# Block on eight cores: query weights loaded in parts, own columns modulated first, maxima by one matmul, turned denominators, second-norm columns moved, output from two queues

### What is the reference?

```python
mod = silu(c) @ ada_w + ada_b                 # six rows of 1024
sh1, sc1, g1, sh2, sc2, g2 = split(mod, 6)
h = rms_norm(x) * (1 + sc1) + sh1
q, k, v, o, gates = split(h @ w_in)           # 4 heads, 128 for q and k, 256 for v
gates = 15 * tanh((gates + b_if) / 15)
log_i, f_pre = split(gates); log_f = log_sigmoid(f_pre)
# mLSTM: running sums of log_f, running maxima of the decay, weighted scores, then
#   num / max(|den|, exp(-m))
hc = rms_norm(heads) * norm_w
x = x + g1 * ((hc * sigmoid(o)) @ w_out)
h = rms_norm(x) * (1 + sc2) + sh2
x = x + g2 * ((silu(h @ w_gate) * (h @ w_up)) @ w_down)
out = rms_norm(x) * final_norm_w
```

### What does the change do?

- The second piece of the query weights (tiles 4 to 7) is loaded in three parts: tiles 4 and 5 ahead of the last two blocks of modulation weights, tiles 6 and 7 singly behind the last block. The queries of tile 7 stand ahead of its gates.
- The modulation of a tile is two instructions: the first 256 columns, which hold the core's own rows, and the other 896. Queries wait for the first alone.
- `c` is loaded behind the fourth slot, and its SiLU comes after the squares. The small loads (biases, mask) go through GpSimd's queue after slot 1 has landed, and all count on one semaphore.
- `row_columns` spread the maxima of four heads with 8 matmuls; now VectorE writes them beside zeros (two new steps) and one matmul with ones spreads them.
- The denominators are turned by four transposes of two rows instead of four matmuls with one column.
- The columns of the second norm's scale are made behind the output projection with those of the shift, ahead of the transposes; the second half of the last gate row comes behind the transposes. One addition makes both.
- The transposes of the last group's activations stand between the halves of the down product of the group before; its weights are split earlier.
- The second half of the output leaves through ScalarE's queue.

```diff
--- before
+++ after
@@ -77,13 +77,18 @@
 NREST = 3 * KD
-ROWS_STEPS = 14
+ROWS_STEPS = 16
...
 GATES_WITH = {2: (0,), 3: (1, 2), 4: (3,), 5: (4,), 6: (5,), 7: (6,)}
-Q_WITH = {3: (0, 1), 4: (2,), 5: (3,), 7: (4,)}
+Q_WITH = {3: (0, 1), 4: (2,), 5: (3,), 6: (4,), 7: (5, 6)}
...
+LAST_QUERIES = ((0, 2), (2, 3), (3, 4))
+OWN_COLS = 2 * P
...
+FEW = 16 * (2 * NQUAD + 3)
@@ -186,6 +191,7 @@
         PS = at("PS", [P, HALF], SM + 1024)
+        MH = at("MH", [P, 2, NH, BLK], SM + 1024)
         gt = at("gates_tanh", [P, CHUNK], SM + 1024)
@@ -288,7 +295,15 @@
         def wait_raw(eng, i):
-            eng.wait_ge(it_in[i % NSEM], 16 * (i // NSEM + 1))
+            eng.wait_ge(it_in[i % NSEM], 16 * (i // NSEM + (i % NSEM != WQ + 1)))
...
+        def wait_query_weights(eng, k):
...
+            if k < 4:
+                wait_raw(eng, WQ)
+            for part, (first, end) in enumerate(LAST_QUERIES):
+                if first <= k - 4 < end:
+                    eng.wait_ge(lq_in[part], 16)
@@ -354,16 +369,25 @@
-            sp.dma_start(craw[:], c_col).then_inc(c_in, 16)
+            def last_queries(part):
...
+                ks = slice(LAST_QUERIES[part][0] * HALF, LAST_QUERIES[part][1] * HALF)
+                sp.dma_start(raws[WQ + 1][:, ks], stream[WQ + 1][:, ks]).then_inc(lq_in[part], 16)
...
             for s in range(NSLOT):
                 sp.dma_start(xn[:, s, :], x[s]).then_inc(x_in[s], 16)
+                if s == 3:
+                    sp.dma_start(craw[:], c_col).then_inc(c_in, 16)
             first(0)
...
                     load(WQ)
-            load(WQ + 1)
+                if k == 5:
+                    last_queries(0)
+            last_queries(1)
+            last_queries(2)
             for i in range(WK, WV):
@@ -376,8 +400,6 @@
                 load(i)
-            sp.wait_ge(e_out_act, 1)
-            sp.dma_start(out[:, HALF:D], xf[:]).then_inc(out_done, 16)
             sp.wait_ge(e_out, 1)
@@ -395,19 +417,21 @@
                                     pattern=[[-QUAD, NQUAD]], channel_multiplier=1).then_inc(const_ok, 1)
+            pool.wait_ge(x_in[1], 16)
+            pool.dma_start(b1[:], ada_first_b).then_inc(few_in, 16)
+            pool.dma_start(brow[:], ada_rest_b[0:2, :].rearrange("m (d p) -> (m d) p", p=P)).then_inc(few_in, 16)
             for j in range(NQUAD):
...
                     r = QUAD * j + (1 - m) * NH
-                    pool.dma_start(bcol[r:r + NH, :], b_if[m * NH:(m + 1) * NH, :]).then_inc(bif_in, 16)
-            pool.dma_start(V[0:NH, :], chain_mask.to_broadcast([NH, NA + NB])).then_inc(mask_in, 16)
-            pool.dma_start(brow[:], ada_rest_b[0:2, :].rearrange("m (d p) -> (m d) p", p=P)).then_inc(br_in, 16)
+                    pool.dma_start(bcol[r:r + NH, :], b_if[m * NH:(m + 1) * NH, :]).then_inc(few_in, 16)
+            pool.dma_start(V[0:NH, :], chain_mask.to_broadcast([NH, NA + NB])).then_inc(few_in, 16)
...
                 nc.gpsimd.tensor_copy(wgc[:, :, (1 - m) * NH:(2 - m) * NH], wg_raw[:, :, m * QUAD:m * QUAD + NH]).then_inc(wgc_ok, 1)
-            pool.wait_ge(mask_in, 16)
+            pool.wait_ge(few_in, FEW)
             nc.gpsimd.tensor_scalar(slot_at[0:1, :], V[0:1, P:(len(MIXED) + 1) * P:P], float(CH), None, ALU.mult).then_inc(slot_ok, 1)
@@ -415,7 +439,7 @@
                 pool.wait_ge(ar_zero, m + 1)
-                pool.dma_start(acc[2 + m][0:1, :], ada_rest_b[2 + m:3 + m, :]).then_inc(ab_in[m], 16)
+                pool.dma_start(acc[2 + m][0:1, :], ada_rest_b[2 + m:3 + m, :]).then_inc(ab_in, 16)
@@ -444,9 +468,6 @@
         def _(act):
-            act.dma_start(b1[:], ada_first_b).then_inc(b1_in, 16)
-            act.wait_ge(c_in, 16)
-            nc.scalar.activation(cact[:], craw[:], ACT.Silu).then_inc(c_act, 1)
             act.wait_ge(set_ok, 3)
@@ -475,15 +496,22 @@
                     keep_xT(s - 2)
+            act.wait_ge(c_in, 16)
+            nc.scalar.activation(cact[:], craw[:], ACT.Silu).then_inc(c_act, 1)
             keep_xT(NSLOT - 2)
             keep_xT(NSLOT - 1)
...
+            def modulate(k, cols, done):
+                nc.scalar.activation(xT[:, k, cols], xT[:, k, cols], ACT.Identity, scale=mod1[:, 2 * k:2 * k + 1],
+                                     bias=mod1[:, 2 * k + 1:2 * k + 2]).then_inc(done, 1)
...
             for k in range(KD):
...
                 act.wait_ge(mod1_ok, k + 1)
-                nc.scalar.activation(xT[:, k, :], xT[:, k, :], ACT.Identity, scale=mod1[:, 2 * k:2 * k + 1],
-                                     bias=mod1[:, 2 * k + 1:2 * k + 2]).then_inc(m_x, 1)
+                modulate(k, slice(0, OWN_COLS), m_own)
+                modulate(k, slice(OWN_COLS, NP), m_x)
@@ -572,7 +600,7 @@
             nc.scalar.activation(sd[:, 9:10], ms[:, 11:12], ACT.Sqrt, bias=mb[:, 0:1], scale=1.0 / D).then_inc(n2_sd, 1)
-            act.wait_ge(md_ok, 2)
+            act.wait_ge(md_ok, 1)
@@ -599,14 +627,12 @@
                     high_up_to(up_item(g + 1, 1))
-                else:
-                    high_up_to(down_item(g))
                 silu(g)
...
                         nc.scalar.copy(g2b[:, j * HALF:(j + 1) * HALF], B[G2_BANK[j]][:]).then_inc(g2_ok, 1)
-                high_up_to(down_item(g))
+                high_up_to(down_item(g + 1) if g == NG - 2 else down_item(g))
                 act_high(g)
@@ -624,6 +650,8 @@
             nc.scalar.activation(xf[:], xf[:], ACT.Copy, scale=rstd[:, 10:11]).then_inc(e_out_act, 1)
+            act.wait_ge(e_out_act, 1)
+            act.dma_start(out[:, HALF:D], xf[:]).then_inc(out_done, 16)
@@ -662,7 +690,7 @@
                 if r == 0:
-                    dve.wait_ge(ab_in[m - 2], 16)
+                    dve.wait_ge(ab_in, 32)
                 dve.wait_ge(ar_ok, n)
@@ -672,9 +700,6 @@
-            dve.wait_ge(b1_in, 16)
-            scale1 = b1[:].rearrange("p (k m) -> p k m", m=2)[:, :, 0:1]
-            nc.vector.tensor_scalar(scale1, scale1, 1.0, None, ALU.add).then_inc(b1_ok, 1)
             dve.wait_ge(const_ok, 5)
@@ -694,11 +719,14 @@
                     keep_xT(s - 1)
+            keep_xT(NSLOT - 1)
+            dve.wait_ge(few_in, FEW)
+            scale1 = b1[:].rearrange("p (k m) -> p k m", m=2)[:, :, 0:1]
+            nc.vector.tensor_scalar(scale1, scale1, 1.0, None, ALU.add).then_inc(b1_ok, 1)
             dve.wait_ge(b1_ok, 1)
-            keep_xT(NSLOT - 1)
             keep_rows(0)
             mod_cols(0)
-            dve.wait_ge(bif_in, 32 * NQUAD)
+            dve.wait_ge(few_in, FEW)
             nc.vector.tensor_scalar(bcol15[:], bcol[:], 1.0 / CAP, None, ALU.mult).then_inc(small_ok, 1)
@@ -711,7 +739,7 @@
             dve.wait_ge(g_act, 2 + NQUAD)
-            dve.wait_ge(mask_in, 16)
+            dve.wait_ge(few_in, FEW)
             A, Bc = slice(0, NA), slice(NA, NA + NB)
@@ -746,6 +774,10 @@
                                                     M[0:NH, NA + NB - BLK:NA + NB], ALU.mult, ALU.subtract))
+            for ch in range(2):
+                o = (NA + NB - BLK, 0)[ch]
+                n = step(nc.vector.tensor_tensor(MH[0:NH, ch], M[0:NH, o:o + BLK].unsqueeze(1).to_broadcast([NH, NH, BLK]),
+                                                 ident[0:NH, 0:NH].unsqueeze(2).to_broadcast([NH, NH, BLK]), ALU.mult))
             assert n == ROWS_STEPS
@@ -788,9 +820,6 @@
                 sum_slots(n)
-            dve.wait_ge(b1_ok, 2)
-            dve.wait_ge(md_mm, 1)
-            nc.vector.tensor_tensor(mod2[:, 0:KD], B[MOD2_BANK[0]][:, 0:KD], b2[:, 0:KD], ALU.add).then_inc(md_ok, 1)
             add_rests(len(rest_left) - KD)
@@ -814,8 +843,8 @@
             dve.wait_ge(thr_ok, 1)
-            nc.vector.tensor_scalar(rden[:], B[DEN_BANK][:, 0:NH], -1.0, None, ALU.mult).then_inc(den_ok, 1)
-            nc.vector.tensor_tensor(den[:], B[DEN_BANK][:, 0:NH], thr[:], ALU.max).then_inc(den_ok, 1)
+            nc.vector.tensor_scalar(rden[:], B[DEN_BANK][:, 0:2 * NH:2], -1.0, None, ALU.mult).then_inc(den_ok, 1)
+            nc.vector.tensor_tensor(den[:], B[DEN_BANK][:, 0:2 * NH:2], thr[:], ALU.max).then_inc(den_ok, 1)
             dve.wait_ge(den_ok, 2)
@@ -878,8 +907,9 @@
                 nc.vector.tensor_scalar(xn2[:, cols], x1[:, cols], rstd[:, 9:10], None, ALU.mult).then_inc(n2_ok, 1)
+            dve.wait_ge(b1_ok, 2)
             dve.wait_ge(md_mm, 2)
-            nc.vector.tensor_tensor(mod2[:, KD:2 * KD], B[MOD2_BANK[1]][:, 0:KD], b2[:, KD:2 * KD], ALU.add).then_inc(md_ok, 1)
+            nc.vector.tensor_tensor(mod2[:], B[MOD2_BANK][:, 0:2 * KD], b2[:], ALU.add).then_inc(md_ok, 1)
@@ -898,12 +928,13 @@
             for g in range(NG):
-                low_up_to(up_item(g + 1, 1) if g + 1 < NG else down_item(g))
+                if g + 1 < NG:
+                    low_up_to(up_item(g + 1, 1))
                 dve.wait_ge(sg_ok, g + 1)
...
                 nc.vector.tensor_tensor(act32[g % 2][:], sg[g % 2][:], B[g % 2][:, DV:2 * DV], ALU.mult).then_inc(act_ok, 1)
-                low_up_to(down_item(g))
```

(45 more changed lines are left out.)

### What does the profiler show before the change?

One profiled execution on the slowest core, in us unless ns is written; L12 is line 12 of the kernel. 1 busy time (PEld: TensorE's weight loads), 2 busy tenths in 40 slices (PEclk: granted clock), 3 DMA queues, 4 the chain that ended last, 5 costly groups with the idle time before them and its releaser, 6 DMA issues.

```text
span 296.9 us, 3687 instructions; the slowest of 8 cores (284.3 to 296.9 us)
## 1 busy us (share of the span) xinstructions
PE 268.9 (91%) x1384; PEld 217.0 (73%) x1384; DVE 198.5 (67%) x256; ACT 143.4 (48%) x186; POOL 17.3 (6%) x41
## 2 busy tenths in 40 slices
PE   0677788899999999999999998999999999999980
PEld 0564555884578889888888776888888888888860
DVE  0686111296717899899773497797679766976644
ACT  5694614950311102466002667768555865577333
POOL 8002000200400010010000000000000000000000
PEclk9979999999799999999999999888888888888886
DMA  7999999999999999999489999999999999900001
GB/s 171 301 344 338 344 341 334 343 342 311 321 332 324 322 333 342 347 338 306 161 262 328 327 338 323 308 357 331 339 341 343 353 286 327 332 32 0 0 0 71
DMA packets 15233, 83.82 MB, mean 282 GB/s; under 512 B 2380, under 2 KB 2540, under 8 KB 7408
## 3 DMA queue, kind: packets, MB, share of 16 engines
q1 hardware_dynamic: 14112, 81.95, 82.9%
q0 software_dynamic: 960, 1.63, 2.2%
q10 hardware_dynamic: 144, 0.01, 0.0%
HBM read 83.04 MB, written 0.52 MB: 281 GB/s over the span
## 4 chain that ended last, share of the span: by engine, by line
PE 79%; DMA 11%; SPq 6%; DVE 1%; issue 1%; ACT 1%; ACTq 0%
PE B L931 39%; DMA raw<-stream 11%; PE B L1089 11%; PE B L1064 10%; PE B L1036 5%; PE B L1112 5%; SPq L342 3%; PE B L1027 3%; SPq L359 2%; PE B L987 1%; PE B L1133 1%; PE B L1083 1%; PE B L1191 1%; SPq L339 1%; PE B L1053 1%
## 5 line engine op out<-in xcount | busy, mean ns | idle before, releaser
L639 DVE TENSOR_TENSOR low<-raw,high 128x2048 fp32r<-128x2048 f32 x37 | 83.7, 2286 | 15.9 <-ACT high L456 15.9
L456 ACT CAST high<-raw 128x2048 fp32r<-128x2048 f32 x37 | 69.5, 1910 | 13.9 <-PE B L1064 9.2
L931 PE MATMUL B<-high,h2H 128*128 128x512 f32 x88 | 38.9, 442 | 1.1 <-DVE h2L L886 1.1
L931 PE MATMUL B<-low,h2H 128*128 128x512 f32 x88 | 37.8, 429 | 0.0
L931 PE MATMUL B<-high,h2L 128*128 128x512 f32 x88 | 37.8, 429 | 0.0
L1089 PE MATMUL B<-PT,xn 128*128 128x256 f32 x144 | 31.5, 380 | 0.0
L1064 PE MATMUL B<-U,xT 128*128 128x256 f32 (+1 forms) x144 | 31.2, 379 | 0.0
L1064 PEld LDWEIGHTS B<-U,xT 128*128 128x128 f32 x144 | 27.4, 190 | 4.1 <-issue 0.5
L1089 PEld LDWEIGHTS B<-PT,xn 128*128 128x128 f32 x144 | 27.3, 190 | 4.1 <-issue 0.5
L667 DVE SCALAR_TENSOR_TENSOR acc<-rest,cact,acc 128x1024 f32<-128x1024 f32 x22 | 28.2, 1280 | 1.7 <-DVE acc L667 0.5
L942 PE MATMUL B<-ident,xn 128*128 128x128 f32 x72 | 12.8, 337 | 12.7 <-DVE xn L694 12.6
(11 more groups left out here) (174 smaller groups left out, 353.3 us busy)
## 6 DMA issues: line engine op xcount, KB each, us to landing
raw<-stream SPq DMA_DIRECT2D x49, 1024.0 KB, 19.5
rest<-ada_rest SPq DMA_DIRECT2D x24, 512.0 KB, 19.1
ada<-ada_first SPq DMA_DIRECT2D x8, 1024.0 KB, 25.2
xn<-x SPq DMA_DIRECT2D x9, 512.0 KB, 12.0
gate<-ada_gates SPq DMA_DIRECT2D x4, 1024.0 KB, 12.0
nwb<-norm_w POOLq DMA_DIRECT2D x1, 512.0 KB, 9.3
x_own<-x POOLq DMA_DIRECT2D x2, 256.0 KB, 9.6
fwb<-final_w POOLq DMA_DIRECT2D x1, 512.0 KB, 11.3
```

The source lines that it names most:

```text
L456: nc.scalar.copy(highs[i][:], raws[i][:]).then_inc(w_H, 1)
L639: nc.vector.tensor_tensor(lows[i][:], raws[i][:], highs[i][:].bitcast(F32), ALU.subtract).then_inc(w_L, 1)
L931: ins = nc.tensor.matmul(out_ap, lhs[a], rhs[b], start=first and i == 0, stop=last and i == 2, skip_group_check=True)
```

### How long did it take before?

| | |
|---|---|
| time, median of 3 runs (us) | 316.45 (315.07 to 317.61) |
| span of the profiled execution, slowest core (us) | 296.9 |
| spans of all cores (us) | 284.3 to 296.9 |
| granted clock, cores 0 to 3, median | 0.982 |
| granted clock, cores 4 to 7, median | 0.942 |
| TensorE matmul, busy share | 91% |
| VectorE, busy share | 67% |
| ScalarE, busy share | 48% |
| chain that ended last: PE, DMA | 79%, 11% |
| bytes moved, mean rate | 83.82 MB, 282 GB/s |
| 20.4 to 52.0 us: TensorE busy, DMA rate | 24.81 us, 341 GB/s |
| 57.3 to 83.2 us: TensorE busy | 25.87 of 25.90 us |
| 83.2 to 148.0 us: TensorE busy | 64.80 of 64.80 us |
| 182.0 to 290.0 us: TensorE busy | 106.66 of 108.00 us |

### What happened to the run time?

The edit cost 1.1% of the run time.

The kernel after took 318.23 us, median of 14 runs (316.80 to 320.25), against 315.23 us for the kernel before (313.19 to 317.61, 14 runs): ratio 1.0107, 95% interval 1.0080 to 1.0134. It became 1% slower; 313.6 us was forecast.

The account below looks back on a forecast made before the run. TensorE was taken to bound nearly everywhere, loads and ScalarE in the front part. Terms 0.6 - 1.0 - 0.7 - 1.0 - 0.3 = -2.4 us, -2.8 with a smoother start: 313.6 us, 8 in 10 within 311.2 to 316.0.

Parts of the forecast that it names:

- 0.6 us lost in the front: Front with maxima: TensorE leaves the U tiles 1.5 us later, maxima cost 0.86 instead of 1.84 us; 0.6 us lost.
- a smoother start: Start of the loads: running smoother, it may add some tenths of gain, taking the sum from -2.4 to -2.8 us.
- the first U copy moves from 58.5 to about 60.0: Front, ScalarE: gates' tanh, exponential and logarithms precede this copy; the third U tile waits, TensorE leaves U tiles 1.5 us later.
- The last modulation product: Front: half the second query piece (512 KB, about 1.5 us) goes ahead of its weights; last modulation put at 52.6 us.
- The U tiles start 1.3 us sooner.: Front, TensorE: the queries end near 55.2 instead of 56.5 us, so the U tiles start 1.3 us sooner.
- The row chain, with two more steps, still arrives in time.: Front: the row chain gets two more steps and was still to arrive in time; no loss counted.
- Maxima, 1.84 to 0.86 us.: Front: the maxima were to cost 0.86 instead of 1.84 us.
- Modulation columns, 1.0 us gained.: Columns (1.68 us) move from ahead of the sums to behind the output projection; a 0.97 us gate row fills h2's wait.
- Denominators, 0.98 to about 0.3 us.: Behind the front: the denominators were to take about 0.3 instead of 0.98 us, 0.7 us gained.
- The last product's wait, 1.0 us.: Last down product: its 1.0 us wait for activations hidden under half of the product before it, 1.0 us gained.
- Two queues, 0.3 us.: Output: leaving through two queues was to gain 0.3 us.
- The way to the other side that was named: Late small loads delay last slot and first modulation some 3 us, late logarithms hold U tiles: 318; slower 0.04.

Follow-up runs that it names:

- the second set of runs: The kernel after, unchanged, run again on another chip beside the kernel before: 313.06 us against 312.52 us.
- the parts behind: Kernel after with all three late query weight parts behind the last modulation weights, queries of tiles 4 to 6 with tile 7: 312.89 us.
- the rest alone: Kernel before with everything of the change but the front part (maxima, denominators, second-norm columns, last transposes, two output queues): 308.56 us against 312.32 us.

### Why was the prediction wrong?

The forecast was 313.6 us, 2.8 us under the 316.45 then known for before: 0.6 us lost in the front (its own terms, 1.5 lost and 0.98 gained, give 0.5), 3.0 us gained behind it, and some tenths from a smoother start. Measured was 318.23 against 315.23 us.

**The main cause.** Three new orders in the front (half of the query piece ahead of the last modulation weights, the last gates behind the last queries, SiLU of `c` just before the modulation) cost more than all that the rest brings. With them undone and all else of the change kept, the kernel took 309.39 us, on a chip where the changed kernel took 313.06 and the kernel before 312.52 us. The front part of the change alone (loads, small loads, SiLU, modulation, queries and gates) made the kernel before 3.3 us slower (315.60 against 312.32), everything but the front part 3.8 us faster (308.56). What the front loses is lost at the U tiles: they ended at 72.2 us instead of 66.8 (medians of eight cores; 70.3 us on the chip of the last comparison). The forecast had them 1.5 us later.

**The step that failed: "the first U copy moves from 58.5 to about 60.0".** That ScalarE's chain behind the gates would hold the third U tile was the right mechanism; its size was off. By medians of the eight cores the first U copy moved from 60.2 to 64.0 us, 3.8 instead of 1.5, and the end of the U tiles by 5.4. Three things made it so.

- A table load. By the forecast's places (55.9 to 60.0 us) tanh, exponential and logarithms take the 4.1 us of before (54.13 to 58.26 us), with one table load ahead of tanh, which runs outside this time while ScalarE waits for the gates, and one ahead of the logarithms. With SiLU moved to just before the modulation, the loaded table served tanh, and the load of 1.28 us came between tanh and the exponential, in the path (62.56 us in the profile after); from tanh's start to the logarithms' end it took 5.4 us. With SiLU early again it stood ahead of tanh (57.21 us), and the exponential followed with no load. The Trainium skill, "ScalarE: Activation LUTs", section "Table sets: the hidden batching unit", says that functions are loaded as named sets and lists tanh with the exponential in one set and also with the sigmoid in another; by that rule one load serves tanh and exponential only if tanh does not find a set of its own already loaded, and the trace agrees: no load stands ahead of tanh after SiLU (24.05 us), and one stands behind it.
- The last modulation product. It was to start 1.1 us later, by the half query piece (512 KB) ahead of its block. It started 2.7 us later (52.9 against 50.2), and 1.8 us later in the second set of runs. The one before it is delayed by the same piece, and the queries of tile 4 now stand in that tile's turn, so TensorE needs 3.2 us for it (49.91 to 53.12 us on core 0 after) and no load sets the pace any more. On two cores (2 and 7) the wait of 2.8 and 2.9 us for the block before was followed by a lower clock, and the product started at 54.5 and 54.9. With all parts behind the last block it started at 50.6. A sum that moved one landing, and not the turn of the engine behind it, missed this.
- The clock. The wait of 3.1 us stood on every core, and behind it the granted clock was 0.66 on core 1: the remaining six U tiles took 8.44 us instead of 5.82, and 7.3 us or more on six cores of eight. With the wait cut to 1.3 us none of the eight lost its clock. The Trainium skill, "TensorE: Matmul & The Clock Gate", section "What's actually happening", has the clock set by how busy the engine has been recently, at one of two levels; the trace of core 1 agrees (1.00 into the wait, 0.50 at its end), while a wait as long left the clock at 1.00 on cores 0 and 4. The forecast priced the wait alone.

Undoing only one or two of the three orders helps little, since the gates and the modulation stand in one chain: with gates and SiLU first 312.09 us, with the parts behind 312.89 us, both against 312.32 us for before on that chip. The late gates and the table load were only undone together, so their shares come from the traces and not from a run of each.

**"The U tiles start 1.3 us sooner."** Missed: they started 0.6 us later (59.6 against 59.0), because the last modulation product came 2.7 us later, which ate the 2.1 us by which the way from it to the first U tile got shorter (8.8 to 6.7 us).

**"The row chain, with two more steps, still arrives in time."** Right; no wait of TensorE for it is in the profile after.

**Maxima, 1.84 to 0.86 us.** Right in kind: 1.18 us in the chain of the slowest core, in a stretch of granted clock 0.81.

**Modulation columns, 1.0 us gained.** Missed. Out of the score stage they brought 1.3 us (from the start of the scores to the start of the sums 36.3 us with the front part alone, whose columns stay where they were, and 35.0 with the rest alone, same chip), but from the end of the output projection to the feed-forward layer it then took 7.7 instead of 6.2 us. The forecast counted the 32 one-column matmuls and the gate row at full clock. The granted clock fell to 0.55 in the columns and was 0.50 behind them, and the eight transposes took 1.81 us and the gate row 1.71 us. With the front part alone, and 16 columns in this place, the clock was 1.00 in the transposes on four of the eight cores (the slowest, 7, among them) and fell to 0.50 behind the columns on the other four; in the profile of before it stayed at 1.00 on all eight. With all 32 columns here it fell on all eight. So this part of the change brought about nothing.

**Denominators, 0.98 to about 0.3 us.** Right: 0.35 us.

**The last product's wait, 1.0 us.** Missed, 0.2 us gained: with the last down piece split earlier, VectorE makes two splits (4.48 us) ahead of the low parts of the group before, and TensorE waits 0.8 us for them.

**Two queues, 0.3 us.** From the end of VectorE's last multiply to the end of the span it was 3.5 us before (293.43 to 296.9) and 3.3 after (313.55 to 316.8): 0.2 us.

**The way to the other side that was named** (the small loads behind one semaphore hold up the last slot and the modulation) isn't what happened: with the small loads still late and the orders undone the kernel was 3.1 us faster than before. Its second half, ScalarE's late logarithms holding the U tiles, was. So that the measured 318.23 us stands so near the 318 named for it is luck.

**What stays open.** The kernel after was 3.0 us over before in the 14 runs, and 0.5 us over in the later comparison on another chip. There cores 4 to 7 set the time; on its cores 0 to 3 the difference was 2.4 us. In the first its mean granted clock was 0.864 over all cores, in the second 0.896, and the U tiles ended 1.9 us later in the first. Whether the lower clock is the reason that the first difference is larger was not tested. And the rest alone gained 3.8 us, while the terms above that could be read (0.7 + 0.6 + 0.2 + 0.2 us, and about nothing for the columns) sum to 1.7 us; there is no profile of before on that chip to find the remainder in.

### What carries over to other kernels?

Before moving a product of one engine behind another, follow the longest chain that leaves it: here the gates looked like the lesser consumer, but tanh, exponential, logarithms and two table loads hang on them and share an in-order engine with the copies that TensorE needs next. Moving an activation to another place can change where a later one needs a table load; look for the table loads in the timeline, not only for the function. And price a wait of TensorE, or a row of one-column matmuls, with the slower clock behind it.

### What did the runs show of the hardware that was not expected?

- In the kernel after, waits of 3.0 to 3.2 us of TensorE were followed by slower matmuls on six of eight cores (48 in 7.3 to 8.4 us); with waits of 1.3 us that happened on none (5.82 us on all eight).
- TensorE was busy for 3.00 of 3.00 us with one-column matmuls in the profile after, and still the granted clock of that stretch was 0.55. The 32 of them took 4.0 to 5.5 us on the eight cores with the rest alone, where 3.36 us was counted. With 16 of them in this place the clock fell behind them on four of eight cores, with 32 on all eight.
- A table load between two activations costs its 1.28 us and hardly more: tanh ends at 62.55, the load starts at 62.56, the exponential at 63.86 us.
